# Turning the input before it is normalised: two-block transformer layer stack in fp32 on one core

**Trace summary.** One profiled execution on the slowest core, in us unless ns is written; L12 is line 12 of the kernel. 1 busy time (PEld: TensorE's weight loads), 2 busy tenths in 40 slices (PEclk: granted clock), 3 DMA queues, 4 the chain that ended last, 5 costly groups with the idle time before them and its releaser, 6 DMA issues.

```text
span 1488.0 us, 22368 instructions
## 1 busy us (share of the span) xinstructions
PE 1475.0 (99%) x8748; PEld 1270.1 (85%) x8748; DVE 1047.2 (70%) x1337; ACT 791.3 (53%) x1039; POOL 17.2 (1%) x42
## 2 busy tenths in 40 slices
PE   8999999999999999999999999999999999999998
PEld 8988988888888889877888888888889877888886
DVE  7999866668566576976865567665677876856656
ACT  7677643334544456765544444444447675454443
POOL 1000000000000001000000000000001000000000
PEclk9999999999999999999999999999999999999999
DMA  9433645557365775524536565466674435445552
GB/s 263 141 114 126 228 143 185 190 189 262 133 219 177 234 226 160 170 85 145 197 131 209 197 226 198 139 203 198 223 241 131 166 86 174 166 167 200 197 179 104
DMA packets 198822, 264.84 MB, mean 178 GB/s; under 512 B 14186, under 2 KB 159972, under 8 KB 198756
## 3 DMA queue, kind: packets, MB, share of 16 engines
q1 hardware_dynamic: 198692, 263.91, 54.4%
q10 hardware_dynamic: 64, 0.02, 0.0%
HBM read 262.86 MB, written 1.05 MB: 177 GB/s over the span
## 4 chain that ended last, share of the span: by engine, by line
PE 98%; DVE 1%; POOL 0%; ACT 0%; issue 0%; DVEq 0%; POOLq 0%; ACTq 0%
PE bank L509 52%; PE bank L583 23%; PE bank L587 12%; PE bank L2244 2%; PE bank L2258 1%; PE bank L488 1%; PE bank L2273 1%; PE bank L952 1%; PE bank L1553 1%; PE bank L1565 1%; PE bank L2248 0%; PE bank L500 0%; PE bank L2275 0%; PE bank L2281 0%; PE bank L1077 0%; DVE wl L446 0%
## 5 line engine op out<-in xcount | busy, mean ns | idle before, releaser
L446 DVE TENSOR_TENSOR wl<-raw,wh 128x2048 fp32r<-128x2048 f32 (+4 forms) x235 | 510.2, 2184 | 169.1 <-ACT wh L439 167.3
L439 ACT CAST wh<-raw 128x2048 fp32r<-128x2048 f32 (+3 forms) x236 | 424.6, 1813 | 111.3 <-PE bank L509 104.1
L583 PE MATMUL bank<-u_parts,wh 128*128 128x512 f32 x1520 | 372.8, 391 | 0.7 <-DVE wl L446 0.5
L583 PEld LDWEIGHTS bank<-u_parts,wh 128*128 128x128 f32 x1520 | 278.9, 188 | 55.7 <-issue 2.4
L509 PE MATMUL bank<-wh,u_parts 128*128 128x512 f32 (+1 forms) x776 | 225.1, 367 | 0.0
L587 PEld LDWEIGHTS bank<-u_parts,wl 128*128 128x128 f32 x1520 | 195.2, 191 | 7.4
L587 PE MATMUL bank<-u_parts,wl 128*128 128x256 f32 x1520 | 198.4, 283 | 0.0
L509 PE MATMUL bank<-wh,hh 128*128 128x512 f32 x440 | 171.7, 390 | 0.5
L509 PE MATMUL bank<-wh,hl 128*128 128x512 f32 x440 | 171.4, 390 | 0.0
L509 PE MATMUL bank<-wl,hh 128*128 128x512 f32 x440 | 171.4, 390 | 0.0
L509 PEld LDWEIGHTS bank<-wh,u_parts 128*128 128x128 f32 x776 | 139.8, 189 | 22.3 <-issue 0.3
(11 more groups left out here) (391 smaller groups left out, 1720.3 us busy)
## 6 DMA issues: line engine op xcount, KB each, us to landing
raw<-ffn_wg SPq DMA_DIRECT2D x44, 1024.0 KB, 5.2
raw<-ffn_wu SPq DMA_DIRECT2D x44, 1024.0 KB, 5.1
raw<-ffn_wd SPq DMA_DIRECT2D x44, 1024.0 KB, 4.9
raw<-w_ff SPq DMA_DIRECT2D x32, 1024.0 KB, 5.2
raw<-w_in SPq DMA_DIRECT2D x28, 1024.0 KB, 5.4
raw<-w_out SPq DMA_DIRECT2D x12, 1024.0 KB, 4.9
raw<-w_gate SPq DMA_DIRECT2D x8, 1024.0 KB, 5.8
raw<-w_in SPq DMA_DIRECT2D x16, 512.0 KB, 6.9
```

The lines of the kernel that those rows point to most:

```text
L439: ins = act.copy(dst, src)
L446: ins = dve.tensor_tensor(dst, src, upper.bitcast(F32), ALU.subtract)
L583: return pe.matmul(two(bank[b + f]), slab_view(wh, slot, KD, WCOLS)[:, k, f * P:(f + 1) * P], u_parts[:, k, :, :], start=f + k == 0, stop= ...
```

**Old kernel.**

| | before |
|---|---|
| median of 3 runs | 1489.49 us (1489.42 to 1489.68) |
| profiled execution, its own time | 1490.03 us |
| its span | 1488.0 us |
| TensorE (PE) busy | 1475.0 us, 99% |
| VectorE (DVE) busy | 1047.2 us, 70% |
| ScalarE (ACT) busy | 791.3 us, 53% |
| chain that ended last | PE 98%, DVE 1% |
| granted TensorE clock, mean | 0.999 of full |

**Computes.**

```python
def rmsnorm(x, g):
    xf = x.astype(jnp.float32)
    y = xf * lax.rsqrt(jnp.mean(xf * xf, axis=-1, keepdims=True) + EPS)
    return (y * g.astype(jnp.float32)).astype(x.dtype)
...
# first block: u = rmsnorm(x, norm_mix);  u @ w_in (1024 x 2048), u @ w_gate (1024 x 2048)
# first 512 columns of u @ w_in feed the state-space branch
```

**Change tried.** The rows of the input are turned as they come, unnormalised, 2 fills after the constants; ScalarE evicts the turned tiles with the gain into sq, and slab 0 is multiplied with those. The per-token factor is put on a diagonal (diag, negated) and spread over all partitions by two products with minus1 (a matrix of -1), so that rstd holds it by column. Slab 0's product is multiplied by rstd as VectorE takes it from its bank (ScalarE did that copy before). VectorE also multiplies the gained tiles by rstd into u_whole, pair by pair, ScalarE rounds them to uh, VectorE subtracts to ul. Slab 1 joins WHOLE_SLABS: it is multiplied unsplit with u_whole, and neither rounded nor split; the next user of its slot is slab 4. The small transpose of b1_pe_start moves behind slab 0's product.

```diff
--- before.py
+++ after.py
@@ -76,8 +76,8 @@
 
 SLABS1 = FF1 // (2 * P)
 SLABS2 = FF2 // (2 * P)
-KC0, KC1, KC2 = 13, 6, 1
-WHOLE_SLABS = (0, 10, 13)
+KC0, KC1 = 2, 3
+WHOLE_SLABS = (0, 1, 10, 13)
 
 
 def shape_tables():
@@ -285,16 +285,15 @@
         norm_out = sem("norm_out")
         norm_v = sem("norm_v")
         vec1_turned, vec1_read = sem("vec1_turned"), sem("vec1_read")
+        rstd_diag, rstd_spread, u_scaled, u_upper = (sem(n) for n in ("rstd_diag", "rstd_spread", "u_scaled", "u_upper"))
         small_h, small_out = sem("small_h"), sem("small_out")
         tok_half = sem("tok_half")
         tok_stats = sem("tok_stats")
         tok_root = sem("tok_root")
         tok_scale = sem("tok_scale")
         tok_out = sem("tok_out")
-        y_act, y_dve = sem("y_act"), sem("y_dve")
         turned = sem("turned")
         down_part = sem("down_part")
-        y_first = sem("y_first")
         gain_in = sem("gain_in")
         res_copy_act = sem("res_copy_act")
         bank_zero = sem("bank_zero")
@@ -483,7 +482,8 @@
             slot = slabs[n][2]
             if half == 0:
                 pe.wait_ge(raw_full[slot], 16 * loads_so_far[n])
-                pe.wait_ge(lin_free[g % 2], g // 2)
+                if g >= 2:
+                    pe.wait_ge(lin_free[g % 2], g // 2)
             for k in range(KD):
                 mm = pe.matmul(bank[b][:, half * T:(half + 1) * T], slab_view(raw, slot, KD, WCOLS)[:, k, half * P:(half + 1) * P],
                                whole_tile(k), start=half + k == 0, stop=k == KD - 1, skip_group_check=True)
@@ -498,7 +498,7 @@
                 pe.wait_ge(norm_v, k + 1)
                 for f in range(2):
                     mm = pe.matmul(bank[4][:, f * T:(f + 1) * T], slab_view(raw, slot, KD, WCOLS)[:, k, f * P:(f + 1) * P],
-                                   whole_tile(k), start=f + k == 0, stop=k == KD - 1, skip_group_check=True)
+                                   sq[:, k, :], start=f + k == 0, stop=k == KD - 1, skip_group_check=True)
             mm.then_inc(used[slot], 1)
 
         def mm3(pe, o, wa, wb, xa, xb, start, stop, swap=False):
@@ -1043,12 +1043,16 @@
 
         def start_parts(dve):
 
-            for k in range(0, KD, 2):
-                two_tiles = slice(k, k + 2)
-                dve.wait_ge(norm_v, k + 2)
-                v = u_whole[:, two_tiles, :]
-                chain(dve, dve_n, dve_chain, dve.tensor_copy(uh[:, two_tiles, :], v))
-                dve.tensor_tensor(ul[:, two_tiles, :], v, uh[:, two_tiles, :].bitcast(F32), ALU.subtract).then_inc(norm_out, 2)
+            per_token = rstd[:, :].rearrange("p (a t) -> p a t", a=1).to_broadcast([P, 2, T])
+            for k in range(0, KD + 2, 2):
+                if k < KD:
+                    dve.wait_ge(norm_v, k + 2)
+                    dve.tensor_tensor(u_whole[:, k:k + 2, :], sq[:, k:k + 2, :], per_token, ALU.mult).then_inc(u_scaled, 1)
+                if k > 0:
+                    done = slice(k - 2, k)
+                    dve.wait_ge(u_upper, k // 2)
+                    dve.tensor_tensor(ul[:, done, :], u_whole[:, done, :], uh[:, done, :].bitcast(F32),
+                                      ALU.subtract).then_inc(norm_out, 2)
 
         def gain_loads(sp, j):
 
@@ -1374,7 +1378,8 @@
                     src = (src if name == "norm_final" else src[0]).rearrange("(k p) -> k p", p=P)
                 eng.dma_start(rows_in[r0:r0 + src.shape[0], 0:P], src).then_inc(vec_in, 16)
         N_VEC = 16 * (len(ROW1) + 1)
-        START_DVE, START_ACT = 2, (2, 2)
+        diag = gflat[:, 0:2 * P].rearrange("p (a c) -> p a c", a=NTT)
+        x_gain = lambda k: sq[:, k, :]
         N_VEC2 = 16 * LAYERS * len(ROW2)
 
         def b1_pe_start(pe):
@@ -1404,16 +1409,18 @@
                                      in1=moments[:, 0, 1:2], op0=ALU.mult, op1=ALU.add).then_inc(tok_stats, 2)
             for n, tt in enumerate((1, 0)):
                 dve.wait_ge(tok_root, n + 1)
-                dve.reciprocal(affine[:, tt, 0:1], affine[:, tt, 0:1]).then_inc(tok_scale, 1)
-                dve.wait_ge(tok_scale, n + 1)
-                dve.tensor_scalar(y_tok[:, tt, 512:], res_tok[:, tt, 512:], affine[:, tt, 0:1], None,
-                                  ALU.mult).then_inc((y_dve, y_first)[n], (START_DVE, 1)[n])
+                link(dve.reciprocal(affine[:, tt, 0:1], affine[:, tt, 0:1]))
+                if n == 0:
+                    dve.wait_ge(consts, 9)
+                dve.tensor_scalar(diag[:, tt, :], ident[:, :], affine[:, tt, 0:1], -1.0, ALU.mult, ALU.mult).then_inc(rstd_diag, 1)
+                if n == 0:
+                    dve.wait_ge(vec1_turned, 1)
+                    dve.tensor_copy(vec1[:, :], bank[0][:, 0:ROWS1]).then_inc(vec1_read, 1)
             dve.wait_ge(vec_in, N_VEC)
             dve.tensor_copy(rows_in[0:ST, 3 * P:4 * P].rearrange("p (g s) -> p g s", g=2),
                             small[0:ST, 0:2].rearrange("p (g o) -> p g o", o=1).to_broadcast([ST, 2, STATES])).then_inc(prep_dve, 1)
-            dve.wait_ge(vec1_turned, 1)
-            dve.tensor_copy(vec1[:, :], bank[0][:, 0:ROWS1]).then_inc(vec1_read, 1)
-            dve.wait_ge(vec1_read, 1)
+            dve.wait_ge(rstd_spread, 1)
+            link(dve.tensor_copy(rstd[:, :], bank[5][:, 0:T]))
             dve.wait_ge(tr_ready, 1)
             dve.tensor_copy(col(CT), bank[1][:, 0:ST]).then_inc(prep_dve, 1)
 
@@ -1676,7 +1683,7 @@
                 pe_slab(pe, n)
                 if g >= 2:
                     pe.wait_ge(lin_free[g % 2], g // 2)
-            if g == 1:
+            if g == 2:
                 pe.wait_ge(norm_out, KD)
             for f in (0, 1) if half is None else (half,):
                 o, c = bank[b][:, f * T:(f + 1) * T], slice(f * P, (f + 1) * P)
@@ -1692,26 +1699,29 @@
         def b1_pe(pe):
             pe.wait_ge(consts, 9)
             keep_clock(pe, KC0, 5)
+            for tt in range(NTT):
+                pe.wait_ge(x_in[tt], 16)
+                for g in range(2):
+                    for k in range(4 * g, 4 * g + 4):
+                        mm = pe.matmul(bank[START_BANKS[g] + tt][:, (k % 4) * P:(k % 4 + 1) * P],
+                                       res_tok[:, tt, k * P:(k + 1) * P], ident[:, :], is_transpose=True, start=k % 4 == 0,
+                                       stop=True, skip_group_check=True)
+                    if tt == NTT - 1:
+                        mm.then_inc(turned, 1)
             pe.wait_ge(vec_in, N_VEC)
             pe.transpose(bank[0][:, 0:ROWS1], rows_in[0:ROWS1, 0:P], ident[0:ROWS1, 0:ROWS1]).then_inc(vec1_turned, 1)
             keep_clock(pe, KC1, 5)
-            for g in range(2):
-                if g == 0:
-                    pe.wait_ge(y_act, START_ACT[0] + START_ACT[1])
-                    pe.wait_ge(y_dve, START_DVE)
-                    pe.wait_ge(y_first, 1)
-                else:
-                    b1_pe_start(pe)
-                for tt in range(NTT):
-                    for k in range(4 * g, 4 * g + 4):
-                        mm = pe.matmul(bank[START_BANKS[g] + tt][:, (k % 4) * P:(k % 4 + 1) * P],
-                                       y_tok[:, tt, k * P:(k + 1) * P], ident[:, :], is_transpose=True, start=k % 4 == 0,
-                                       stop=True, skip_group_check=True)
-                mm.then_inc(turned, 1)
-            keep_clock(pe, KC2, 5)
+            for n, tt in enumerate((1, 0)):
+                pe.wait_ge(rstd_diag, n + 1)
+                mm = pe.matmul(bank[5][:, tt * P:(tt + 1) * P], minus1[:, :], diag[:, tt, :], start=n == 0, stop=True,
+                               skip_group_check=True)
+            mm.then_inc(rstd_spread, 1)
             pe_first(pe)
+            b1_pe_start(pe)
             upper = lambda off: ((lambda k: bh[:, off + k, :]), (lambda k: bl[:, off + k, :]))
-            pe_slab1(pe, 1)
+            pe.wait_ge(u_scaled, KD // 2)
+            pe_whole(pe, 1, 0)
+            pe_whole(pe, 1, 1)
             pe_slab1(pe, 2)
             pe_slab1(pe, 3)
             pe_slab1(pe, 4, 0)
@@ -1933,16 +1943,13 @@
             act.activation(affine[:, 1, 0:1], moments[:, 1, 1:2], ACT.Sqrt, bias=quarter[:, 1:2]).then_inc(tok_root, 1)
             act.wait_ge(tok_stats, 2)
             act.activation(affine[:, 0, 0:1], moments[:, 0, 1:2], ACT.Sqrt, bias=quarter[:, 1:2]).then_inc(tok_root, 1)
-            for n, tt in enumerate((1, 0)):
-                act.wait_ge(tok_scale, n + 1)
-                act.activation(y_tok[:, tt, 0:512], res_tok[:, tt, 0:512], ACT.Identity,
-                               scale=affine[:, tt, 0:1]).then_inc(y_act, START_ACT[n])
             act.wait_ge(vec1_read, 1)
             for k in range(KD):
                 act.wait_ge(turned, k // 4 + 1)
-                act.activation(by_half(scaled_tile(k)), turned_tile(k), ACT.Identity,
-                               scale=v1("norm_mix")(k)).then_inc(norm_v, 1)
-            act_round(act, 1)
```

(9 more changed lines are left out.)

**Predicted.** TensorE was taken to bind, with any delay there arriving whole at the end; -1.3 (earlier start) + 4.3 (stand) + 1.1 (unsplit second slab) + 1.5 (late B factors) = 5.6 us, so 1495.0 us, range 1492.3 to 1499.0.

**After the run.** Run time stayed within half a per cent, up by 0.5%.

| | before | after |
|---|---|---|
| median | 1489.49 us (1489.42 to 1489.70, 5 runs) | 1497.16 us (1496.62 to 1497.52, 5 runs) |
| profiled execution, its own time | 1490.03 us | 1497.17 us |
| its span | 1488.0 us | 1495.2 us |
| TensorE (PE) busy | 1475.0 us | 1477.7 us |
| granted TensorE clock, mean | 0.999 | 0.997 |

The change made the kernel slower: 7.67 us by the medians, ratio 1.005 with a 95% interval of 1.0036 to 1.0065, so a small loss, but a clear one. The forecast was 1495.0 us in a range of 1492.3 to 1499.0.

The account below looks back on a forecast made before the run.

Parts of the forecast that it names:

- The first slab starts 1.3 us earlier, at 10.8: Kernel start: the turn needs only the input, 16 transposes at about 0.25 us; first slab from about 10.8, 1.3 us gained.
- TensorE stands 4.3 us for four multiplies, two subtractions and a small copy: Between first and second slab: VectorE's scaling starts only at 17.7 us, operations about 0.69 us each; TensorE stands 4.3 us.
- The second slab costs 1.1 us more unsplit: Second slab, from 22.0 us: unsplit it takes 6.9 us against 5.76 for 48 products, 1.1 us in the sum.
- up to 3 us: After the roughly 4 us gap: TensorE's products may run slow again as the first did, up to 3 us, outside the sum.
- The late slot costs another 1.5 us, as ScalarE comes late with the B factors: Fifth slab's load waits until 28.9, lands some 7 us later; B-factor copies end near 49.5, wanted about 47.9: 1.5 us.
- The strongest way to end not slower: First slab starts at 9.6, multiplies cost 0.42 us, ScalarE catches up: about 2 us left, 1491.5; same 0.10, faster 0.05.

**Why the prediction held, and where its sum was off.**

The cause of the loss is the order of two waits. The change has VectorE scale the turned tiles behind a copy that waits for a small transpose, and TensorE issues that transpose only behind the first slab's product. VectorE stood 6.7 us for it while it already had all that the scaling needs, and TensorE then stood (was idle) 4.2 us for the scaling. With the transpose put back ahead of the first slab, and all else of the change kept, the kernel took 1490.49 us against 1489.77 for the one before (ratio 1.0005, 0.9996 to 1.0015), instead of 7.67 us more. With the transpose moved in the kernel before, and nothing else changed, it took 1498.75 us, 9.0 us more.

- "The first slab starts 1.3 us earlier, at 10.8." In the profiled execution it started at 10.42, 1.67 us earlier. The transposes took 3.41 us for 16, 0.21 each, where I had put 0.25. But not all of the 1.67 is the change: the profiled execution of before took 0.54 us more than its median. The old start moves with the landing of the input: where the reduction of its second half began at 6.31, 6.00 and 5.56 us, the slab began at 12.09, 11.61 and 10.86 (the last in the kernel with the small transpose moved, 0.16 us less ahead of the slab). With the new start that reduction began at 5.85 to 6.03 us, and TensorE came to the end of its preparations at 10.42 to 10.44 each time. By the medians the new start is worth about 0.9 us: of two kernels that both leave the second slab unsplit and have the small transpose ahead, the one with the old start took 1491.37 us and the one with the new start 1490.49.
- "TensorE stands 4.3 us for four multiplies, two subtractions and a small copy." From the end of the first slab to the start of the second it was 4.35 us, at 0.68 to 0.69 us an operation. The Trainium skill, VectorE: DVE Perf Modes, section on the TRN2 errata, gives (N+151)/0.96 ns for an fp32 tensor_tensor, 691 ns at 512 elements; the trace agrees (684 to 693 ns).
- "The second slab costs 1.1 us more unsplit." This was the step that was mis-sized most: the slab took 9.44 us and not 6.9. Its product runs in 6.91 us only at a granted clock of 1.00. The clock had fallen to 0.50, 1.2 GHz, while TensorE stood, and the first 4.6 us of the slab ran at that level, 2.3 us lost. I had named this and left it out of the sum, as an "up to 3 us" beside it. That the idle stand brings the clock down was shown by filling it with products with zeros: the clock stayed at 1.00, the slab took 7.17 us, and the kernel 1494.27 us. The 0.26 us from 6.91 to 7.17 are not the clock; their cause stays open. The Trainium skill, TensorE: Matmul & The Clock Gate, section "Why this matters for your kernels", warns of the same thing, that an idle gap between bursts of products throws the clock back to half; this trace and the filled run agree. With the clock right, the 1.15 us is what it should be: the kernel before with only that slab unsplit took 1.6 us more (ratio 1.0011, 1.0001 to 1.0021), 1.15 of it seen in the slab and some 0.5 from the late load named below.
- "The late slot costs another 1.5 us, as ScalarE comes late with the B factors": the fifth slab's load takes the place of the unsplit slab and waits until TensorE is done with it. TensorE's wait for those factors (of the state-space branch, which ScalarE copies out of the banks) cost 0.27 us, and 0.07 in the run where the stand was filled. The chain of events was as described, but the load landed in 6.0 us, not 7. From the end of the second slab the path through load, rounding and copies took 19.2 us against 19.0 of TensorE's own work; where the two are so close, one us on one link was most of the term.
- The sum was 5.6 us: -1.3 + 4.3 + 1.1 + 1.5. By the profiles it is -1.67 + 4.35 + 1.15 + 2.53 + 0.27 = 6.6 at the first products with these factors, then 0.5 us from a load that landed late near 363 us, 7.2 in all, as the spans have it. By the medians it is 7.67; with the 0.9 us that the start is worth there in place of 1.67, the same terms give 7.9. The sum left out 2.5 us in the second slab and 0.5 us of late load and had 1.2 us too much in the slot term. The errors cancelled in part, which is luck; the time lay 2.2 us above the forecast, inside a range that left room for the clock's "up to 3 us".
- "The strongest way to end not slower" supposed a start at 9.6 and multiplies at the cost of a cast. Neither came.

What stays open: the last 0.5 us. The late load near 360 us appears in the changed kernel, in the one with the transpose put back and in the one with the slab unsplit, and not in the filled one nor in the one with only the transpose moved. From issue to landing it took 8.5 and 8.4 us in the two kernels that split the second slab, and 8.9 to 9.2 in the four that do not, of which three show the step. Nothing run here tells whether the change, or merely its shift in time, brings it about.

**What to carry to other kernels.**

When an engine's list is reordered, look at what each wait of the other engines stands in front of: VectorE stopped here at a wait for a 0.2 us transpose whose result nothing urgent needed, with all the urgent work behind it in its list. When a stand of TensorE of some us is forecast, put the slow clock behind it into the sum as a term of its own, priced from the products that follow; here it was 2.3 us on a stand of 4.2. If the stand can't be removed, cheap products in it give most of that back.

**What the runs showed of the hardware.**

The price of the slow clock did not grow with the stand. After a stand of 4.2 us the clock stayed at 0.50 for 4.6 us of work, and the next 32 products lost 2.3 us (9.44 against 7.17 with the stand filled). After a stand of 7.1 us it stayed there for 3.3 us, and the next products lost 1.7 us (21.86 against 20.15 for the same 168). In both the price was half of the time that TensorE worked at the slow clock, and not a share of the stand. In the second case, too, the clock was at 0.50 when the work resumed:

```profile
24.00:25.00 1.00, 0.01 (x1) 0.01 (x1) 1.00 (x2) 0.00 (x0) 0.00 (x0) 0.50 0.00 0
25.00:26.00 1.00, 1.00 (x4) 1.00 (x5) 0.86 (x6) 0.11 (x1) 0.00 (x0) 0.50 0.00 0
...
28.00:29.00 1.00, 1.00 (x9) 1.00 (x9) 0.84 (x6) 1.00 (x2) 0.00 (x0) 0.85 1.06 368
```

These are rows of the kernel before with only the transpose moved, by stretches as above.

At the very start the granted clock does not tell all. In the kernel before, its column says 1.00 from 4.8 us on:

```profile
4.80:6.00 1.20, 1.14 (x5) 1.14 (x6) 1.09 (x3) 0.00 (x0) 1.20 (x4) 1.00 0.91 269
```

Yet its first 13 products with zeros took 3.14 us, 0.24 each, while 30 of the same products later, in the filled stand, took 3.86 us, 0.13 each. The next 6 behind those 13, in the kernel before and in the one with only the transpose moved:

```profile
8.14 1.36 PE bank L1077 x6
```

```profile
8.05 0.75 PE bank L1077 x6
```

They took 0.23 and 0.13 us each from nearly the same moment, so TensorE came up to speed at different times in the two executions. The first record of the granted clock begins at about 9.9 us in the one trace and at about 7.8 in the other, and the column shows time without a record as 1.00. Some of what looks like a later or earlier start is this: the 16 transposes behind these products took 2.26 us in the first and 1.94 in the second.
